# State-space layer: the chunk recurrence as a real scan per block in a turning frame, with tiles sent through memory one by one

**Profiler page.** The page is one execution under the profiler, slowest core; times in us unless marked ns, Lnnn a source line. Parts: engine busy times, 40 slices in busy tenths (PEclk is TensorE's granted clock), DMA queues, the critical chain, the costliest instruction groups (busy, mean ns, idle before and its releaser), DMA issues.

```text
span 3724.4 us, 41729 instructions
## 1 busy us (share of the span) xinstructions
PE 3229.5 (87%) x17798; PEld 2640.1 (71%) x17798; DVE 1689.7 (45%) x2783; ACT 980.5 (26%) x1476; POOL 76.5 (2%) x86
## 2 busy tenths in 40 slices
PE   7887676798997796999898888999899989886799
PEld 7864466686777794888663456888788868773698
DVE  5523233506775564332424444333433243675554
ACT  3310002202223343222321333222322222322433
POOL 0011200000000000000000000000000000000000
PEclk9986758897999897999996899999999999988999
DMA  5464323242342341222310002222222223100253
GB/s 197 150 208 184 121 102 112 102 148 101 109 154 100 130 161 58 102 84 91 113 67 13 1 1 79 92 90 93 88 102 84 93 100 130 49 26 0 69 178 128
DMA packets 74522, 373.52 MB, mean 100 GB/s; under 512 B 23496, under 2 KB 24552, under 8 KB 39200
## 3 DMA queue, kind: packets, MB, share of 16 engines
q1 hardware_dynamic: 53744, 350.77, 26.7%
q0 software_dynamic: 4448, 15.62, 1.3%
q10 hardware_dynamic: 16144, 4.46, 0.7%
HBM read 365.16 MB, written 3.29 MB: 99 GB/s over the span
## 4 chain that ended last, share of the span: by engine, by line
PE 80%; DVE 12%; ACT 3%; DMA 2%; issue 2%; ACTq 1%; POOL 0%; DVEq 0%; POOLq 0%
PE bank L273 17%; PE bank L275 16%; PE bank L274 16%; PE bank L1011 3%; PE bank L1856 2%; PE bank L681 2%; PE bank L2348 1%; PE bank L2341 1%; PE bank L1872 1%; PE bank L1796 1%; DVE w_lo L260 1%; PE bank L1099 1%; PE bank L1599 1%; PE bank L702 1%; PE bank L580 1%
## 5 line engine op out<-in xcount | busy, mean ns | idle before, releaser
L260 DVE TENSOR_TENSOR w_lo<-ring,w_hi 128x1024 fp32r<-128x1024 f32 (+3 forms) x527 | 572.0, 1093 | 709.4 <-ACT w_hi L252 708.0
L273 PE MATMUL bank<-x_hi,w_hi 128*128 128x256 f32 (+1 forms) x2480 | 842.6, 340 | 58.6 <-DVE x_lo L339 36.7
L274 PE MATMUL bank<-x_lo,w_hi 128*128 128x256 f32 (+1 forms) x2480 | 836.5, 337 | 0.0
L275 PE MATMUL bank<-x_hi,w_lo 128*128 128x256 f32 (+1 forms) x2480 | 836.2, 337 | 0.0
L252 ACT CAST w_hi<-ring 128x1024 fp32r<-128x1024 f32 (+3 forms) x527 | 491.3, 943 | 912.8 <-PE bank L275 813.8
L273 PEld LDWEIGHTS bank<-x_hi,w_hi 128*128 128x128 f32 x2480 | 473.1, 191 | 114.6 <-issue 24.3
L274 PEld LDWEIGHTS bank<-x_lo,w_hi 128*128 128x128 f32 x2480 | 473.1, 191 | 50.0 <-issue 1.2
L275 PEld LDWEIGHTS bank<-x_hi,w_lo 128*128 128x128 f32 x2480 | 473.3, 191 | 49.8
L273 PE MATMUL bank<-u_hi,w_hi 128*128 128x512 f32 (+1 forms) x704 | 263.9, 375 | 3.4 <-DVE w_lo L260 3.3
L275 PE MATMUL bank<-u_hi,w_lo 128*128 128x512 f32 (+1 forms) x704 | 255.4, 363 | 0.0
L274 PE MATMUL bank<-u_lo,w_hi 128*128 128x512 f32 (+1 forms) x704 | 255.3, 363 | 0.0
(11 more groups left out here) (505 smaller groups left out, 4377.4 us busy)
## 6 DMA issues: line engine op xcount, KB each, us to landing
ring<-in_ada_s SPq DMA_DIRECT2D x40, 1024.0 KB, 7.9
ring<-in_conv_in SPq DMA_DIRECT2D x32, 1024.0 KB, 4.8
ring<-in_ada_r SPq DMA_DIRECT2D x32, 1024.0 KB, 4.9
ring<-in_f00a SPq DMA_DIRECT2D x22, 1024.0 KB, 4.9
ring<-in_f01a SPq DMA_DIRECT2D x22, 1024.0 KB, 4.8
ring<-in_f10a SPq DMA_DIRECT2D x22, 1024.0 KB, 4.8
ring<-in_f11a SPq DMA_DIRECT2D x22, 1024.0 KB, 4.8
ring<-in_ple SPq DMA_DIRECT2D x32, 640.0 KB, 3.9
```

The lines of the kernel that those rows point to most:

```text
L260: dve.tensor_tensor(fr(lo[:, 0:w]), self.ring[:, c % NS, at:at + w], hi[:, 0:w], SUB).then_inc(*self.lo_done.up())
L273: pe.matmul(out, wh, xh, start=start and k == 0, stop=False)
L274: pe.matmul(out, wh, xl, start=False, stop=False)
L275: mm = pe.matmul(out, wl, xh, start=False, stop=stop and end)
```

**Old kernel.**

- median of 3 runs: 3724.45 us (3724.4 to 3730.11)
- time of the profiled execution: 3725.72 us
- span of the profile: 3724.4 us
- granted TensorE clock, mean: 0.911
- TensorE busy: 3229.5 us (87%)
- VectorE busy: 1689.7 us (45%)
- ScalarE busy: 980.5 us (26%)
- GpSimd busy: 76.5 us (2%)
- data read from HBM: 365.16 MB, 99 GB/s over the span

**Task.**

```python
def s5_mixer(x, w_in, lam_re, lam_im, log_dt, b_re, b_im, c_re, c_im, d_skip, w_glu, b_glu, w_out):
    u, z = jnp.split(x @ w_in, 2, axis=-1)
    ug = u.reshape(bsz, seqlen, SSM_GROUPS, SSM_GROUP)       # 64 groups of 16
    a_bar = jnp.exp(lam * dt)                                # complex, 64 states in each group
    b_bar = ((a_bar - 1.0) / lam)[..., None] * b_mat
    bu = jnp.einsum("blgh,gph->blgp", ug, b_bar)
    states = lax.associative_scan(_ssm_combine, (a_seq, bu), axis=1)[1]   # s_t = a s_(t-1) + bu_t
    y = jnp.einsum("blgp,ghp->blgh", states, c_mat).real + d_skip * ug
    y = jax.nn.gelu(y)
    y = y * jax.nn.sigmoid(y @ w_glu + b_glu)
    return (y * jax.nn.silu(z)) @ w_out
```

**Change tried.** The chunk recurrence is done per block of 16 groups. The chunk inputs are multiplied by a table `turn` of cosines and sines, joined by two TensorE products (identity and a swap of the halves), and go through one real scan of VectorE whose factor is the magnitude of the chunk's eigenvalue and is zero at the first chunk of each group. The result is turned back in the same way. CA, AB and TT have two places each, used by blocks in turn, and a block's steps are interleaved with those of the next. GpSimd's products move to VectorE. The tiles of u and y go through memory one by one, y after each block. The parameters are loaded to a place that the layer before doesn't use, ScalarE copies u out of PSUM in place of VectorE, and the gated projection starts on the first six tiles of y. The modulation chunks are spread anew (4, 4, then 8 in each of three blocks, then 8).

```diff
+    UF, UP, YF = r(KT, SL, SC), r(G, SC), r(KT, SL, SC)
+    CAs, ABs = [r(BG, SL + 1, GH) for _ in range(2)], [r(BG, SL, GH) for _ in range(2)]
+    ABT, t2, turn = r(BG, P), r(BG * (SL + 1) * GH), r(2, G, SC)
+    W, ZB, YP, decay = (r(BG, SC) for _ in range(4))
+    PWr, PWi = r(SL + 1, G), r(SL + 1, G)
+    swap, unswap = r(P), r(P)
+    assert r.at <= m.stage_at + TAIL_ROOM, r.at - m.stage_at
+
+    r.at = m.stage_at + TAIL_ROOM
...
+    fill = lambda i, b, local: 8 * i + 4 * local + b
...
+    by_head = lambda sc, k: bass.AP(tensor=sc.tensor, offset=k * P * T, ap=[[SC, 8], [8 * SC, GH * SL], [1, SC]])
+    by_step = lambda sc, k: bass.AP(tensor=sc.tensor, offset=k * P * T, ap=[[8 * SC, SL], [SL * 8 * SC, GH], [1, 8 * SC]])
+
+    def u_write(k):
+        pool.wait_ge(*s.u_out.at(k + 1))
+        pool.dma_start(by_head(sc1, k), UF[:, k, :, :]).then_inc(*u_wrote[k % 2].up())
...
-        pool.wait_ge(*s.u_out.at(KT))
-        pool.dma_start(sc1.rearrange("(p n) -> p n", p=P), flat(UF)).then_inc(*s.u_wrote.up())
-        pool.wait_ge(*s.u_wrote.at(1))
-        for k in range(SL):
-            src = bass.AP(tensor=sc1.tensor, offset=k * SC,
-                          ap=[[KT * T, GH], [T, KT], [GH * KT * T, 8], [1, SC]])
-            pool.dma_start(UP[k * GH:(k + 1) * GH, :, :].rearrange("h (m g) c -> h m g c", g=8),
-                           src).then_inc(*s.u_in.up())
...
+        u_write(0)
+        for k in range(1, KT):
+            u_write(k)
+            u_read(k - 1)
+        u_read(KT - 1)
...
-            pool.tensor_tensor(s2, back(RPi), over(B2, SL), MUL).then_inc(*s.s2.up())
...
-            pool.tensor_tensor(s9, pw, over(C2, n), MUL).then_inc(*s.s9.up())
...
+            y_write(pool, i, s.y_wrote)
+            pool.wait_ge(*s.y_wrote.at(BM * i + BM))
+            y_read(pool, i, s.y_in)
...
+        def turn_b(i):
+            pe.wait_ge(*s.ab.at(i + 1))
+            for b in range(4):
+                o = ring_bank(fill(i, b, 0))
+                for g in range(4):
+                    mm = pe.transpose(o[:, P * g:P * g + P], flat(ABs[i % 2][:, 4 * b + g, :, :]), m.ident)
+                mm.then_inc(*s.turned.up())
+
+        def inputs(i):
+            for e in range(2):
+                pe.wait_ge(*u_in[e].at(i + 1))
+            pe.wait_ge(*s.rot_bank.at(fill(i, 3, 0) + 1))
+            if i:
+                pe.wait_ge(*s.rot.at(i))
+            for g in range(BG):
+                mm = pe.matmul(bank[3][:, SC * g:SC * g + SC], ABT[:, g, :], UP[:, BG * i + g, :], start=True, stop=True)
+            mm.then_inc(*s.v_done.up())
+
+        def local(i):
+            pe.wait_ge(*s.ca.at(i + 1))
+            for b in range(4):
+                o = ring_bank(fill(i, b, 1))
+                for g in range(4):
+                    mm = pe.matmul(o[0:GH, P * g:P * g + P], B1[:, BG * i + 4 * b + g, :],
+                                   flat(CAs[i % 2][:, 4 * b + g, 0:SL, :]), start=True, stop=True)
+                mm.then_inc(*s.k_done.up())
+
+        def turned_in(i):
+            pe.wait_ge(*s.rot.at(i + 1))
+            if i:
+                pe.wait_ge(*s.zc.at(i))
+            pe.matmul(bank[4][:, :], m.ident, flat(X[:, 0, :, :]), start=True, stop=False)
+            pe.matmul(bank[4][:, :], swap, flat(X[:, 1, :, :]), start=False, stop=True).then_inc(*s.w_done.up())
+
+        def turned_back(i):
+            pe.wait_ge(*s.back.at(i + 1))
+            pe.matmul(bank[4][:, :], m.ident, flat(XZ[:, 0, :, :]), start=True, stop=False)
+            pe.matmul(bank[4][:, :], unswap, flat(XZ[:, 1, :, :]), start=False, stop=True).then_inc(*s.z_done.up())
+
+        def outputs(i):
+            pe.wait_ge(*s.zc.at(i + 1))
+            pe.wait_ge(*toe[i % 2].at(SL * (i // 2) + SL))
+            if i:
+                pe.wait_ge(*s.yp.at(i))
+            for g in range(BG):
+                o = bank[5][:, SC * g:SC * g + SC]
+                pe.matmul(o, TTs[i % 2][:, g, :], UP[:, BG * i + g, :], start=True, stop=False)
+                mm = pe.matmul(o, flat(CAs[i % 2][:, g, 1:SL + 1, :]), ZB[:, g, :], start=False, stop=True)
+            mm.then_inc(*s.y_done.up())
...
+        turn_b(0)
...
-        ada_tensor(m, ada, 16)
-        pe.wait_ge(*s.u_in.at(SL))
+        ada_tensor(m, ada, 4)
+        inputs(0)
+        local(0)
+        ada_tensor(m, ada, 4)
         for i in range(4):
-            if i:
-                pe.wait_ge(*s.ks.at(4 * i))
-            ada_tensor(m, ada, 2)
-            pe.wait_ge(*s.us.at(i + 1))
-            pe.wait_ge(*s.ab.at(i + 1))
-            for g in range(16):
-                mm = pe.transpose(bank[g // 4][:, P * (g % 4):P * (g % 4 + 1)], flat(AB[:, g, :, :]), m.ident)
-                if g % 4 == 3:
...
-                o0, o1 = bank[0][:, 32 * g:32 * g + 32], bank[1][:, 32 * g:32 * g + 32]
-                pe.matmul(o0, ABT[:, g, :], u, start=True, stop=True)
-                pe.matmul(o1[0:64, :], ABT[:, g, 64:128], u, start=True, stop=True)
-                mm = pe.matmul(o1[64:128, :], ABT[:, g, 0:64], u, start=True, stop=True)
-            mm.then_inc(*s.v_done.up())
-            ada_tensor(m, ada, 2)
...
+            if i < 3:
+                turn_b(i + 1)
+            turned_in(i)
+            if i < 3:
+                ada_tensor(m, ada, 4)
+                inputs(i + 1)
+            turned_back(i)
+            if i < 3:
+                local(i + 1)
+                ada_tensor(m, ada, 4)
+            outputs(i)
...
-        pe.wait_ge(*s.zz.at(1))
-        pe.wait_ge(*s.toe.at(4 * SL))
-        for g in range(G):
-            o = bank[g // 16][:, 32 * (g % 16):32 * (g % 16) + 32]
-            pe.matmul(o, TT[:, g, :], UP[:, g, :], start=True, stop=False)
-            mm = pe.matmul(o, flat(CA[:, g, 1:SL + 1, :]), ZZ[:, 0:SC, 0, g], start=False, stop=True)
-            if g % 16 == 15:
-                mm.then_inc(*s.y_done.up())
...
+        early = list(range(KT - BM))
+        pe.wait_ge(*s.gelu.at(3))
+        for i in range(4):
+            glu(i, early)
+        pe.wait_ge(*s.gelu.at(4))
+        for i in range(4):
+            glu(i, [KT - 2, KT - 1])
         pe.wait_ge(*ada.row.at(ADA_SSM))
-        for c in range(4):
-            w = m.take(cg + c)
-            for e in range(2):
-                i = 2 * c + e
-                for k in range(KT):
-                    mm = pe.matmul(bank[i][:, 0:T], w[:, (e * KT + k) * P:(e * KT + k + 1) * P],
-                                   yf[:, k, :], start=k == 0, stop=k == KT - 1)
-                mm.then_inc(*(m.give(cg + c) if e else s.glu.up()))
+        for i in range(4, KT):
+            glu(i, list(range(KT)))
...
+            for k in range(SL):
+                act.dma_start(TTs[i % 2][k * GH:(k + 1) * GH, :, k * GH:P],
+                              KS[0:GH, :, 0:(SL - k) * GH]).then_inc(*toe[i % 2].up())
...
+            act.wait_ge(*s.z_done.at(i + 1))
             if i:
-                act.wait_ge(*s.toe.at(SL * i))
-            for b in range(4):
-                act.wait_ge(*s.turned.at(4 * i + b + 1))
-                act.copy(flat(ABT[:, 4 * b:4 * b + 4, :]), bank[b][:, :]).then_inc(*s.abt.up())
-            ada_scalar(m, ada, i % 2)
-            act.wait_ge(*s.k_done.at(i + 1))
-            act.wait_ge(*s.v_read.at(2 * i + 2))
-            for b in range(4):
-                act.copy(flat(KS[0:GH, 4 * b:4 * b + 4, :]), bank[2 + b][0:GH, :]).then_inc(*s.ks.up())
-            act.wait_ge(*s.ks.at(4 * i + 4))
-            for k in range(SL):
-                act.dma_start(TT[k * GH:(k + 1) * GH, 16 * i:16 * i + 16, k * GH:P],
-                              KS[0:GH, :, 0:(SL - k) * GH]).then_inc(*s.toe.up())
+                act.wait_ge(*s.y_done.at(i))
+            act.copy(flat(ZB), bank[4][:, :]).then_inc(*s.zc.up())
+            if i < 3:
+                leave_local(i + 1)
+                ada_scalar(m, ada, 1)
+            act.wait_ge(*s.y_done.at(i + 1))
+            if i:
+                act.wait_ge(*s.y_wrote.at(BM * i))
+            act.copy(flat(YP), bank[5][:, :]).then_inc(*s.yp.up())
+        y_write(act, 3, s.yl_wrote)
+        act.wait_ge(*s.yl_wrote.at(BM))
+        y_read(act, 3, s.yl_in)
...
+        for _ in range(3):
+            step()
+            tt(w3, th, th, MUL).then_inc(*V.did())
+            dve.scalar_tensor_tensor(th, th, 2.0, w2, MUL, MUL).then_inc(*V.did())
+            step()
+            dve.tensor_scalar(w2, w3, -2.0, 1.0, MUL, ADD).then_inc(*V.did())
...
-        dve.memset(TT, 0.0).then_inc(*V.did())
-        dve.memset(ZZ[:, 0, :, :], 0.0).then_inc(*V.did())
-        dve.wait_ge(*s.u_in.at(SL))
...
+        def turn_in(i):
+            step()
+            dve.wait_ge(*s.v_done.at(i + 1))
+            if i:
+                dve.wait_ge(*s.w_done.at(i))
+            v = bank[3][:, :].rearrange("p (g c) -> p g c", g=BG)[:, :, 0:SC - 1]
+            tt(X[:, :, :, 1:SC], v.unsqueeze(1).broadcast_to([P, 2, BG, SC - 1]), turn[:, :, block(i), 1:SC],
```

(236 more changed lines are left out.)

108 lines of the change are left out of this document (30 added, 78 removed).

**Predicted.** It took one long chain through several engines, TensorE half idle, to bound the state-space layer; 233 us of TensorE work plus about 15 us of waits gave 248 us for 354.6, so 3618 us, range 3592 to 3655.

**Outcome.** The kernel now needs 3.8% less time.

The kernel after took 3584.85 us (median of 4 runs, 3577.36 to 3589.12) against 3725.74 us (4 runs, 3724.4 to 3730.11): 140.9 us less, ratio 0.9618 with an interval of 0.9597 to 0.9639. The prediction was 3618 us with a range from 3592 us, so the direction was right and the gain was larger than the range allowed. The profiled execution took 3589.12 us, its span is 3587.8 us.

The account below looks back on a forecast made before the run.

Parts of the forecast that it names:

- modulation products: TensorE's modulation rows after 259 us, put at 61 us from the trace of the kernel before.
- transposes: TensorE's transposes in the state-space layer, estimated at 15 us.
- the 37 us of serial steps: Serial recurrence, 469.5 to 507.0 us, to be replaced by four scans of 512 elements, 30 small steps less.
- swapped products: Input products with swapped halves on TensorE, which the change drops; no time of their own in the sum.
- input products: TensorE's input products, 64 at 0.43 us each, 27 us in all.
- 16 wide products: Added TensorE products with identity or swap weights, estimated at 1.5 us each, 24 us together.
- local kernels: TensorE's local kernels, four times 5.35 us, 21 us in all.
- 15 us of waits: Exposed waits: last block's scan with its handoffs, y's last two tiles beyond the modulation products, the first weights.
- output products: TensorE's 128 output products at 0.43 us each, 55 us, not shrunk because 32-column products keep half clock.
- 33 us more in each of four blocks: Strongest slower case: uncovered handoffs, software-queue pieces and Toeplitz copy, giving some 3745 us; chance of slower 0.02.
- the first weights: Wait for the first weights, one of three exposed waits put at about 15 us together.
- y's way through memory: Each block's stores and loads put under the next block; only the last two tiles exposed, within about 15 us.

**Why the gain was foreseen and its size was not.**

**The main cause of the outcome is overlap.** The kernel after is 140.9 us faster. Between the input projection and the end of the gated projection TensorE's idle time fell from 118.6 us to 31.6 us, which is 87 us of the 136.3 us that this stretch lost; the other 49 us are less busy time. With its blocks in series and its parameter chain begun only after the input projection, and every other part of the change kept, the kernel after took 3681.3 us, 96.4 us more. The blocks in series alone cost 59.2 us, the late parameter chain alone 40.2 us. These prices are upper bounds of what overlap was added: in that run VectorE's products of the next block followed the outputs and cost waits of 21.1 us, where the kernel before had formed them under the Toeplitz copy, and TensorE stood idle for 34.9 us where the kernel before ran modulation products.

**One piece of it was not tried by itself: where the modulation products stand.** The kernel before ran 18 of their 40 chunks ahead of block 0's transposes, from 259.6 to 301.8 us, most of them as fast as the weights came in (407 GB/s in that stretch), and the transposes began at 305.7 us. In the kernel after block 0's transposes begin at 258.8 us and the chunks stand in fours between the blocks' steps. What of the gain goes to this order alone is open, and so is what makes up the 45 us that are left without the two overlaps.

**The recurrence was nearly worthless as a target by itself.** The prediction named the 37 us of serial steps as a piece of the chain that the scans replace. With 29 of the 30 steps left out the kernel before gained 6.6 us. The outputs then waited for the last block's Toeplitz copy, which landed at 500.3 us, 6.6 us ahead of where the recurrence had let them start; even without that copy TensorE had modulation products until 491.3 us. The row in the chain of waits gave the length of the link, not what its removal is worth. In the prediction's sum this did no harm, because it replaced the whole chain by TensorE's work and didn't subtract link by link.

**The swapped products were on the chain at half clock.** The prediction dropped them from its sum, rightly: without them the kernel before was 30.6 us faster (14.9 us for a block's input products at a granted clock of 0.50, against 7.05 us). The change pays some of that back with 16 wide products, 23.5 us of TensorE's time (6.5, 6.3, 5.4 and 5.3 us for the four lines); the prediction had 24 us.

**Waits that the prediction named but didn't price.** Keeping the local kernels in another place than the transposed products made the kernel before 22.4 us faster: the copies of the next block had waited for eight DMAs, 14 us from the last copy to landing. The change has that too: it keeps the local kernels in the tile of the products AB, which now has two places, and no longer in that of the transposed ones.

**The step that failed: the prices of TensorE's products.** The prediction said that the new stretch would last 248 us: 233 us of TensorE's work, priced from the trace of the kernel before, and 15 us of waits. The stretch lasted 218.4 us, 186.9 us of work and 31.6 us of waits. The work was over-sized by 46 us and the waits under-sized by 17 us. Term by term:

| TensorE's term | predicted, us | measured busy, us |
|---|---|---|
| modulation products | 61 | 44.8 |
| output products | 55 | 49.7 |
| input products | 27 | 18.3 |
| local kernels | 21 | 14.7 |
| transposes | 15 | 11.9 |
| wide products | 24 | 23.5 |
| last projection | 30 | 29.8 |

The measured terms add up to 192.7 us, since in the profile neighbouring groups overlap a little at their ends; the stretch has 186.9 us of busy time. The counts are as the prediction had them. What differs is the granted clock, 0.65 on average over the stretch before and 0.77 after (only the 15 us for the transposes were a guess above the 9.5 us that they took before). Sixteen input products took 3.69 us in block 0 of the kernel after, right behind modulation products at a clock of 1.00, and 6.97 us in block 1, at 0.50, where the last two chunks before them had waited 2.6 us for weights. The prediction held them at half clock everywhere. The output products, which it put at 0.43 us each, kept that price in three blocks (13.8 us for 32 products at a clock of 0.50); in block 0, again right behind modulation products, they took 8.2 us.

That the clock rose because TensorE waits less is at best a part of it. In the run with both overlaps taken away TensorE was idle for 108.7 us, yet the modulation products took 43.0 us and the input products 15.6 us, no more than in the kernel after; local kernels and transposes took 36.7 us together, about what was predicted (36). So the two terms with the largest error, modulation and input products, were too dear for the new order with or without the waits. In the kernel before most of the first 18 chunks ran one at a time as their weights came, 1.9 us each at half clock and 1.1 us at full clock; in the new order four mostly follow each other with their weights there, 3.6 us for the four. That the order is what sets their clock is read from these rows; no run changed it alone.

Two smaller slips: TensorE was not half idle before but a third (118.6 of 354.7 us), and 33 us more in each of four blocks on top of 3618 us gives 3750 us, not 3745.

**Waits: weights, and one of the hidden ways that wasn't hidden.** Of the 31.6 us of waits 14.1 us are for the weights of modulation products, in nine pieces all along the stretch; the prediction had only the first weights. Another 9.8 us are y's way through memory, which it put under eight chunks of modulation products, with little beyond. From the last output product to the gated projection the kernel after takes 27.9 us (419.7 to 447.6 us), with TensorE busy for 12.3 us of it; the kernel before took 21.7 us. ScalarE's timeline in the kernel after shows it:

```profile
419.74 0.59 ACT L861 COPY t<-bank 128x512 f32<-128x512 f32 x1 [13.95 <-PE bank L751]
420.36 1.83 ACTq L669 DMA_DIRECT2D scratch_y<-t  x2
430.35 13.57 ACTq L673 DMA_DIRECT2D t<-scratch_y  x2
444.01 0.59 ACT L593 COPY row<-bank 128x512 f32<-128x512 f32 x1 [23.69 <-issue]
444.62 1.28 ACT L869 ACT_TABLE_LOAD   x1
445.91 1.67 ACT L869 ACTIVATE t<-t 128x512 f32<-128x512 f32 x3
```

Two reads of 128 KB hold ScalarE's queue for 13.6 us, while data moves at 416 GB/s (430 to 444 us), most of it weights, and the GELUs of the six tiles that had been back since 406 us stand behind them in program order. So the gated projection didn't start early: the first GELUs ran at 445.9 us. TensorE was through with its modulation products at 437.8 us, so no more than 9.8 us hang on these reads. That the weight loads are what slows these two reads was read from the two rates side by side and not tried.

**What to carry to other kernels.**

Price a link in a chain of waits by what stands right behind it, not by its length: 37 us of steps were worth 6.6 us, a shared tile 22 us. Where a change puts TensorE's products into another order, take their durations at both levels of the clock and put the fast one into the range: sixteen input products took 3.69 us in one block and 6.97 us in the next. Count the waits for weights over the whole stretch, not only the first. When an experiment takes an overlap away, see that it doesn't take away one that was there before, too. And after moving work under other work, look at the order inside each engine's queue: what was meant to start early can stand behind an issue that takes long.

**What the runs showed of the hardware.**

TensorE can be busy all the time and still be granted half its clock. Stretches of the kernel after, with one of the kernel before as the last row (start and end; length; busy time of PE, PEld, DVE, ACT, POOL; granted clock, DMA share, GB/s):

```profile
309.00:312.00 3.00, 3.00 (x28) 3.00 (x29) 0.00 (x0) 0.00 (x0) 0.00 (x0) 1.00 1.01 403
315.00:318.00 3.00, 3.00 (x16) 3.00 (x16) 0.67 (x1) 0.00 (x0) 0.00 (x0) 0.50 1.04 367
321.00:324.00 3.00, 3.00 (x14) 0.88 (x15) 0.71 (x1) 0.59 (x1) 1.43 (x3) 0.87 0.92 168
345.00:348.00 3.00, 3.00 (x16) 3.00 (x15) 0.00 (x0) 0.00 (x0) 0.00 (x0) 0.50 1.04 332
507.00:561.80 54.80, 54.80 (x256) 54.67 (x256) 0.00 (x0) 1.76 (x3) 0.00 (x0) 0.50 0.00 1
```

After modulation products the first output products of block 0 still run at 2.4 GHz (28 instructions in 3 us); by 315 us, with no idle time in between, the clock is 1.2 GHz and 3 us hold 16 of them. Transposes and wide products follow (317.0 and 320.8 us), and the clock is back by 324 us. In the kernel before, 54.8 us of output products without a gap ran at 0.50 throughout. The Trainium skill, "TensorE: Matmul & The Clock Gate", section "What's actually happening", says that the slow level is the default and activity releases it; the two levels agree with these rows. The rows add that the busy time of a profile doesn't tell the level: the engine is busy for the whole of all five stretches, and three of them are at half clock.

A small DMA landed later beside large ones. In the kernel before, the Toeplitz copies of the first three blocks landed 6.8 to 7.9 us after their last issue. With 29 of the recurrence's 30 steps left out, the last block's landed 23.1 us after it, in a stretch with a DMA share of 0.97 and 352 GB/s of data, mostly weights. Issuing takes longer too: the eight issues of such a copy held ScalarE for 6.9 to 7.2 us in those blocks of the kernel before, and for 12.0 to 15.0 us in blocks 1 to 3 of the kernel after, where weights were loading beside them. That the loads are the reason was not tried.
